# Latent attention scores as three products of high and low parts, with the rotary rows of the queries made as one tile

## The chip, the core and the metric

One core of one Trainium2 chip runs the whole program in one launch. The metric is the device time of that launch in microseconds (us), lower being better. Three runs of the kernel before took 2322.37, 2323.30 and 2323.84 us; the median is 2323.3 us.

## What is computed

A decoder trunk of two layers over 1024 tokens with 1024 channels. Each layer has a mixer of three head groups (a state-space scan, latent attention, attention in a window of 128) whose outputs go through one projection, and then a gated channel mixer. The change touches the latent attention, which has 4 heads with 64 plain and 32 rotary rows each:

```
def apply_rope(x, cos, sin):
    x1, x2 = jnp.split(xf, 2, axis=-1)
    return jnp.concatenate([x1 * cos - x2 * sin, x1 * sin + x2 * cos], axis=-1)

def mla_mixer(p, q_norm_g, w_uq, kv_norm_g, w_ukv, cos, sin):
    cq, ckv, k_rope = jnp.split(p, [MLA_Q_RANK, MLA_Q_RANK + MLA_KV_RANK], axis=-1)
    qh = (rmsnorm(cq, q_norm_g) @ w_uq).reshape(bsz, s, MLA_HEADS, MLA_NOPE + MLA_ROPE)
    q_nope, q_rope = jnp.split(qh, [MLA_NOPE], axis=-1)
    q_rope = apply_rope(q_rope, cos, sin)
    kv = (rmsnorm(ckv, kv_norm_g) @ w_ukv).reshape(bsz, s, MLA_HEADS, MLA_NOPE + MLA_V)
    k_nope, v = jnp.split(kv, [MLA_NOPE], axis=-1)
    k_rope = apply_rope(k_rope[:, :, None, :], cos, sin)
    qf, kf = [q_nope, q_rope], [k_nope, k_rope shared by the heads]
    return causal_block_attention(qf, kf, v, 1.0 / math.sqrt(MLA_NOPE + MLA_ROPE))
```

## The kernel before

Activations lie with channels on the partitions and the 1024 tokens along the free axis, all in SBUF. Every engine has its own instruction list, and semaphores with fixed counts tie the lists together; the order is written out by hand. A layer runs in stages: input projection with the scan woven in (tiles `hHi`, `hLo`, weights `wHi`, `wLo`), the latent projections, the attention units, the output projection, the channel mixer. The large projections already work with "high and low parts": an fp32r copy (hi) of a float32 tile and the rest (lo), multiplied as hi by hi, lo by hi and hi by lo into one bank (lines 1083, 1143, 1513, 1528). The small ones and all of the attention are float32 matmuls.

**Latent projections** (from line 1296). TensorE makes one bank of 128 rows for each of the four heads from the weights `wuq`: 64 plain rows, 32 rotary rows (`a`) and the same 32 rows with halves exchanged (`b`). The helper `mm` issues float32 matmuls of up to 512 columns. ScalarE copies the plain rows, scaled, to `qh` (`mlaQ`, line 1861); VectorE makes the rotary rows of each head with three instructions on 32 partitions (lines 2371, 2372, 2374) from the table `cs`. Then TensorE makes the key rows of two heads at a time (line 1311), which ScalarE copies to `kh` (`mlaK`, line 1868), and the values (line 1318), copied to `vt` (`mlaV`, line 1871). The rotary key rows lie in `misc`; four transfers on ScalarE's queue (line 1865) put them into rows 64 to 95 of each `kh`.

**Attention units.** 32 units follow, 24 of latent attention ("m": a block of 128 queries, of two heads while at most 512 keys are seen and of one head after that) and 8 of the window ("s"). For unit u TensorE does `transposes(u)`, `scores(u + 2)`, `values(u - 1)`; VectorE masks the scores and takes their least value in `least(u)` (lines 2394, 2395), after copying half of the transposed probabilities (line 753); ScalarE takes the exponentials (line 1893 for "m", 1888 for "s") and copies the other half. `scores(0)` and `scores(1)` are the two halves of the first block. Banks 0 and 1 hold scores in turn, bank 2 transposes, bank 3 the outputs.

**Beside it.** GpSimd multiplies next layer's modulation weights (`ada_products`, lines 1616 to 1621) in the first layer, fed through two `raw` buffers by the queue of SP (`load_ada`, line 785); then it normalises the scan's output (`scan_normed`, lines 1653, 1655), of which ScalarE makes `ssdHi` (line 1922) at units 21, 23, 25 and 26. SP's queue also loads the weights and, late in the units, half of x back from DRAM (`xtail`, lines 866, 868).

## Time and profile before

| | us |
|---|---|
| median of 3 runs | 2323.3 |
| the profiled execution, its own time | 2323.07 |
| its span, first to last instruction | 2321.2 |
| TensorE busy (share of the span) | 2262.2 (97%) |
| VectorE busy | 1629.5 (70%) |
| ScalarE busy | 1098.5 (47%) |
| GpSimd busy | 1021.0 (44%) |
| granted TensorE clock, mean | 0.991 |

The profile lists each engine's instructions with line, tiles, start and duration. A float32 matmul shows as two records, each with its own weight load; an fp32r matmul shows as one. The end of a matmul is modelled, so what a stream of them costs is read from the distance between starts. The chain of work that ended last is followed back from the last instruction to whatever released each step. Layer 0 has its latent projections at 305.6 to 326.6 us and its attention units until 438.5 us; layer 1 the same some 1133.6 us later. These 133 us in each layer are what the change touches.

### The profile page before, as it was taken

How to read it: one execution, taken by the hardware profiler on the slowest of the kernel's cores; microseconds unless marked ns; L12 is line 12 of the kernel's file. 1: busy time of each engine (PE TensorE's matmuls, PEld its weight loads, DVE VectorE, ACT ScalarE, POOL GpSimd, SP SyncE). 2: the span in 40 equal slices, each digit the busy share in tenths (PEclk: the TensorE clock that was granted, in tenths of full speed). 3: DMA queues.
4: the chain of work that ended last, by engine and by line, in shares of the span. 5: the costliest groups of instructions: out<-in, count | busy, mean ns of one | idle time of the engine just before them, and what ended most of it. 6: DMA issues, size and time to landing. Idle time of an engine off the chain costs nothing.

```text
span 2321.2 us, 30787 instructions
## 1 busy us (share of the span) xinstructions
PE 2262.2 (97%) x11305; PEld 1832.5 (79%) x11305; DVE 1629.5 (70%) x2096; ACT 1098.5 (47%) x1813; POOL 1021.0 (44%) x660
## 2 busy tenths in 40 slices
PE   6999999999999999999999999999999999999998
PEld 5887866787788888888878787668878888888887
DVE  7885468449866676778888744772796767667886
ACT  5355547434444444444543464762454444444445
POOL 3222377345987777300012124043389777760000
PEclk7999999999999999999999999999999999999999
DMA  8732223342333333477456131014323333347763
GB/s 315 283 125 76 75 68 105 110 136 64 103 116 97 118 96 110 159 282 252 148 216 244 55 84 49 3 40 160 117 67 102 114 91 114 91 135 258 256 208 114
DMA packets 266789, 310.83 MB, mean 134 GB/s; under 512 B 30893, under 2 KB 185312, under 8 KB 265615
## 3 DMA queue, kind: packets, MB, share of 16 engines
q1 hardware_dynamic: 265231, 306.87, 40.5%
q8 instruction: 91, 1.49, 0.3%
q10 hardware_dynamic: 688, 1.18, 0.2%
q0 software_dynamic: 720, 0.81, 0.1%
q14 instruction: 59, 0.48, 0.1%
HBM read 246.27 MB, written 61.49 MB: 133 GB/s over the span
## 4 chain that ended last, share of the span: by engine, by line
PE 84%; DVE 7%; issue 2%; ACT 2%; DMA 1%; POOL 1%; SPq 1%; DVEq 0%; ACTq 0%; POOLq 0%
PE bank L1513 31%; PE bank L1083 18%; PE bank L1528 17%; PE bank L1143 6%; PE bank L1344 1%; PE bank L1376 1%; PE bank L1304 1%; DVE hLo L2167 1%; PE bank L1404 1%; SPq L527 1%; DVE xT L2161 1%; DMA raw<-in_ffn_w_up_dram 1%; PE bank L1233 1%; DMA adaw<-in_ada_w_dram 1%; ACT swaProb L1888 1%
## 5 line engine op out<-in xcount | busy, mean ns | idle before, releaser
L1003 POOL TENSOR_TENSOR wLo<-raw,wHi 128x1024 fp32r<-128x1024 f32 x66 | 162.5, 2463 | 405.7 <-ACT wHi L1005 405.7
L1706 POOL TENSOR_TENSOR prodLo<-comb,prodHi 128x512 fp32r<-128x512 f32 x160 | 234.3, 1471 | 122.7 <-ACT prodHi L1045 122.7
L1513 PE MATMUL bank<-tHi,prodHi 128*128 128x512 f32 x640 | 250.4, 391 | 6.1 <-DVE tLo L2558 4.1
L1513 PE MATMUL bank<-tHi,prodLo 128*128 128x512 f32 x640 | 249.7, 390 | 0.0
L1513 PE MATMUL bank<-tLo,prodHi 128*128 128x512 f32 x640 | 249.5, 390 | 0.0
L1528 PE MATMUL bank<-gateHi,downHi 128*128 128x512 f32 x616 | 240.3, 390 | 0.0
L1528 PE MATMUL bank<-gateHi,downLo 128*128 128x512 f32 x616 | 239.7, 389 | 0.0
L1528 PE MATMUL bank<-gateLo,downHi 128*128 128x512 f32 x616 | 239.7, 389 | 0.0
L1045 ACT ACTIVATE prodHi<-comb 128x512 fp32r<-128x512 f32 x160 | 100.5, 632 | 249.1 <-PE bank L1513 229.3
L2503 DVE SCALAR_TENSOR_TENSOR ub<-bank,ffp,ub 128x1023 f32<-128x1023 f32 x88 | 112.8, 1282 | 141.9 <-ACT ub L1974 140.3
L1513 PE MATMUL bank<-hHi,prodHi 128*128 128x512 f32 x480 | 187.2, 390 | 6.4 <-POOL prodLo L1706 3.8
L1513 PE MATMUL bank<-hHi,prodLo 128*128 128x512 f32 x480 | 186.8, 389 | 0.0
L1513 PE MATMUL bank<-hLo,prodHi 128*128 128x512 f32 x480 | 186.8, 389 | 0.0
L1083 PE MATMUL bank<-hHi,wHi 128*128 128x512 f32 x576 | 184.8, 402 | 0.0
L1083 PE MATMUL bank<-hLo,wHi 128*128 128x512 f32 x576 | 178.2, 391 | 0.0
L1083 PE MATMUL bank<-hHi,wLo 128*128 128x512 f32 x576 | 177.4, 389 | 0.0
L1005 ACT ACTIVATE wHi<-raw 128x1024 fp32r<-128x1024 f32 x66 | 69.6, 1057 | 220.4 <-PE bank L1083 145.1
L1706 POOL TENSOR_TENSOR prodLo<-raw,prodHi 128x512 fp32r<-128x512 f32 x120 | 165.4, 1406 | 0.0
L1513 PEld LDWEIGHTS bank<-tHi,prodHi 128*128 128x128 f32 x640 | 120.5, 188 | 33.2 <-DVE tLo L2558 4.9
L1513 PEld LDWEIGHTS bank<-tHi,prodLo 128*128 128x128 f32 x640 | 120.5, 188 | 25.1
L1513 PEld LDWEIGHTS bank<-tLo,prodHi 128*128 128x128 f32 x640 | 120.6, 188 | 24.9
L1528 PEld LDWEIGHTS bank<-gateHi,downHi 128*128 128x128 f32 x616 | 115.6, 188 | 24.5 <-issue 0.8
(414 smaller groups left out, 5352.7 us busy)
## 6 DMA issues: line engine op xcount, KB each, us to landing
raw<-in_ffn_w_up_dram SPq DMA_DIRECT2D x88, 512.0 KB, 4.8
gateRaw<-gateOut SPq DMA_DIRECT2D x154, 256.0 KB, 4.2
adaE<-in_ada_w_dram SPq DMA_DIRECT2D x64, 512.0 KB, 6.5
gateOut<-gateSums SPq DMA_DIRECT2D x22, 1024.0 KB, 5.6
raw<-in_w_in_dram SPq DMA_DIRECT2D x34, 512.0 KB, 4.0
downRaw<-in_ffn_w_down_dram SPq DMA_DIRECT2D x66, 256.0 KB, 3.7
raw<-in_w_out_dram SPq DMA_DIRECT2D x28, 512.0 KB, 3.9
downCols<-in_ffn_w_down_dram SPq DMA_DIRECT2D x24, 512.0 KB, 3.6
```

The source lines that it names most:

```text
L527: sp.dma_start(adaw[i][:], ada_w[0, k * P:(k + 1) * P, g * D:(g + 1) * D]).then_inc(s[f"mod_loaded{i}"], 16)
L1003: eng.tensor_tensor(lo[:], raw[slot][:], fview(hi[:]), ALU.subtract).then_inc(s["split_lo"], 1)
L1005: eng.activation((early_hi if n in (N_OUT0, N_PRE + 2) else third_hi if n == 2 else wHi[slot])[:], raw[slot][:], ACT.Copy).then_inc(s["spl ...
L1045: act.activation(sHiW[idx][:], product_source(js, idx), ACT.Copy).then_inc(s["us_hi"], 1)
L1083: last = mm(half(pair, hf), w(k), r(k)[:, HALF * hf:HALF * (hf + 1)], start=first and q == 0, stop=last_k and q == 2)
L1143: last = mm(o, w[n % 2][:, k * P:(k + 1) * P], r(k)[:, cols], start=first and q == 0, stop=last_k and q == 2)
L1233: last = mm(o, xd[:, h, :], Mt[g][:, q, :], start=True, stop=True)
L1304: last = mm(half(h, hf), wuq[:, k, h, :], cq[:, k, HALF * hf:HALF * (hf + 1)], start=k == 0, stop=k == 1)
L1513: last = mm(o, w[idx][:, c0], moving(idx, kp, hi), start=kp == 0 and q_ == 0, stop=kp == 3 and q_ == 2)
L1528: last = mm(down_bank(p, m), w[ring(n)][:, m * P:(m + 1) * P], g[ring(n)][:], start=i == 0 and q == 0, stop=i == NK - 1 and q == 2)
L1706: pool.tensor_tensor(sLoW[idx][:], product_source(js, idx), fview(sHiW[idx][:]), ALU.subtract).then_inc(s["us_lo"], 1)
L2503: dve.scalar_tensor_tensor(out=y[:, d:T], in0=bank[2 * q + b][:, 0:T - d], scalar=ffp[:, col:col + 1], in1=y[:, d:T], op0=ALU.mult, op1=AL ...
```

## The change

- `mm` of `scores` for latent units becomes three fp32r matmuls into the same columns: `qHi` by `kHi`, `qHi` by `kLo`, `qLo` by `kHi`.
- ScalarE makes `kHi` and `qHi` (fp32r) where it made `kh` and `qh`; VectorE makes `kLo` and `qLo` as the rest, one instruction of 64x1024 for each head.
- `wuq` is laid out anew: tile 0 holds the 32 rotary rows of all four heads, tile 1 the exchanged halves, tiles 2 and 3 the plain rows of two heads each. The rotary arithmetic is done once for 128 partitions (`queryRope`), with tables `cosFour` and `sinFour`, which are written to DRAM once at the start (`csOut`, 8 stores) and loaded in each layer by SP when the input projection has ended.
- `queryRopeHi` (ScalarE) and `queryRopeLo` (VectorE) are put into rows 64 to 95 of `qHi` and `qLo` by 8 transfers on SP's queue, `keyRopeHi` and `keyRopeLo` into those of `kHi` and `kLo` by 8 on ScalarE's.
- TensorE's order of the projections: keys first, then the two rotary tiles, the values, and the two plain query tiles last.
- In the first layer SP issues the loads of modulation weights from the third on only behind the query transfers; the first two wait behind the tables.
- `rstdAll` moves and is spread by two transfers of 512 KB in place of one of 1024 KB. The load of the second half of `xtail` also waits for the last `scores`.

The diff, cut to what is spoken of below:

```diff
@@ SP, start of the program
             load_win(sp, w_in[0:1], 1, 1, s["next_loaded1"])
+            sp.wait_ge(s["rope_sin"], 2)
+            for t in range(2):
+                for h in range(MLA_H):
+                    sp.dma_start(cs_out[t, 32 * h:32 * h + 32, :], cs[64 + 32 * t:96 + 32 * t, :]).then_inc(s["cs_stored"], 16)
+            sp.wait_ge(s["cs_stored"], 128)
@@ SP, in each layer
+            def load_rope_tables():
+                sp.wait_ge(s["pack_used"], nth("pack_used", N_WIN))
+                for t, dst in enumerate((cosT, sinT)):
+                    sp.dma_start(dst[:], cs_out[t]).then_inc(s["uproj_loaded"], 16)
+            def place_query_rope():
+                sp.wait_ge(s["mp_kv"], nth("mp_kv", 6))
+                for h in range(MLA_H):
+                    sp.dma_start(fview(qHi[h][64:96, :]), fview(qrHi[32 * h:32 * h + 32, :])).then_inc(s["k_rope"], 16)
+                sp.wait_ge(s["mp_q"], nth("mp_q", 8))
+                sp.wait_ge(s["mp_full"], nth("mp_full", 6))
+                for h in range(MLA_H):
+                    if h == 0:
+                        sp.wait_ge(s["k_rope"], nth("k_rope", 16 * 12))
+                    if h == 2:
+                        sp.wait_ge(s["mp_full"], nth("mp_full", 8))
+                    sp.dma_start(fview(qLo[h][64:96, :]), fview(qrLo[32 * h:32 * h + 32, :])).then_inc(s["k_rope" if h < 2 else "uproj_loaded"], 16)
...
+                    load_rope_tables()
+                    if onward:
+                        load_ada(range(2))
+                    place_query_rope()
                 if n == N_OUT0 and onward:
-                    load_ada()
+                    load_ada(range(2, ADA_PACKS))
@@ TensorE
+            for t in range(2):
+                pe.wait_ge(s["mp_q"], nth("mp_q", 5 + t))
+                query_tile(2 + t, 2 + t)
             def scores(u):
                 if u < 2:
-                    pe.wait_ge(s["mp_kv"], nth("mp_kv", 6 + 2 * u))
+                    pe.wait_ge(s["mp_kv"], nth("mp_kv", 9 + 2 * u))
+                    pe.wait_ge(s["mp_q"], nth("mp_q", 10 + 2 * u))
+                    if u == 0:
+                        pe.wait_ge(s["k_rope"], nth("k_rope", 16 * 14))
+                    else:
+                        pe.wait_ge(s["uproj_loaded"], nth("uproj_loaded", 16 * 14))
...
-                            last = mm(bank[u % 2][:, q * HALF + a:q * HALF + b], qh[h][0:96, i * BLK:n], kh[h][0:96, a:b], start=True, stop=True)
+                            mm(o, qHi[h][0:96, i * BLK:n], kHi[h][0:96, a:b], start=True, stop=False)
+                            mm(o, qHi[h][0:96, i * BLK:n], kLo[h][0:96, a:b], start=False, stop=False)
+                            last = mm(o, qLo[h][0:96, i * BLK:n], kHi[h][0:96, a:b], start=False, stop=True)
@@ ScalarE, the last of its copies
+            for h in range(MLA_H):
+                act.wait_ge(s["mp_full"], nth("mp_full", 7 + h // 2))
+                A(qHi[h][0:64, :], rows_of(2, h), ACT.Copy, scale=-MLA_SCALE).then_inc(s["mp_kv"], 1)
@@ VectorE, the last of its instructions ahead of least(0)
+            for h in range(MLA_H):
+                dve.wait_ge(s["mp_kv"], nth("mp_kv", 8 + h))
+                dve.scalar_tensor_tensor(out=qLo[h][0:64, :], in0=bank[2 + h // 2][64 * (h % 2):64 * (h % 2) + 64, :], scalar=-MLA_SCALE,
+                                         in1=fview(qHi[h][0:64, :]), op0=ALU.mult, op1=ALU.subtract).then_inc(s["mp_q"], 1)
```

TensorE's list from the end of the input projection to the first scores of layer 0, before. `cq` and `ckv` are the normalised latents, `mlaQ` and `mlaK` the heads.

```order
L1304 MATMUL bank0<-cq_71,wuq_127 128x512 x4
L1304 MATMUL bank1<-cq_71,wuq_127 128x512 x4
L1304 MATMUL bank2<-cq_71,wuq_127 128x512 x4
L1304 MATMUL bank3<-cq_71,wuq_127 128x512 x4
L1311 MATMUL bank0<-ckv_72,wukv_128 128x512 x2
L1311 MATMUL bank1<-ckv_72,wukv_128 128x512 x2
L1318 MATMUL bank2<-wukv_128,ckv_72 128x256 x4
L1318 MATMUL bank3<-wukv_128,ckv_72 128x256 x4
L1344 MATMUL bank0<-mlaK0_120,mlaQ0_116 128x128
```

And now, with line numbers of the changed kernel:

```order
L1351 MATMUL bank0<-ckv_72,wukv_143 128x512 x2
L1351 MATMUL bank1<-ckv_72,wukv_143 128x512 x2
L1346 MATMUL bank2<-cq_71,wuq_142 128x512 x4
L1346 MATMUL bank3<-cq_71,wuq_142 128x512 x4
L1361 MATMUL bank0<-wukv_143,ckv_72 128x256 x4
L1361 MATMUL bank1<-wukv_143,ckv_72 128x256 x4
L1346 MATMUL bank2<-cq_71,wuq_142 128x512 x4
L1346 MATMUL bank3<-cq_71,wuq_142 128x512 x4
L1391 MATMUL bank0<-mlaKHi0_120,mlaQHi0_116 128x128
L1392 MATMUL bank0<-mlaKLo0_128,mlaQHi0_116 128x128
L1393 MATMUL bank0<-mlaKHi0_120,mlaQLo0_124 128x128
```

The number of projection matmuls is the same; the last thing ahead of the scores is now a query tile, where it was the values.

VectorE's list between the scan's last chunk and `least(0)` (whose first instruction is the mask by `band`), before, of the last two heads:

```order
L2371 SCALAR_TENSOR_TENSOR ropeTmp_126<-bank2,cs_66 32x1024
L2372 SCALAR_TENSOR_TENSOR bank2<-bank2,cs_66 32x1024
L2374 TENSOR_TENSOR mlaQ2_118<-bank2,ropeTmp_126 32x1024
L2371 SCALAR_TENSOR_TENSOR ropeTmp_126<-bank3,cs_66 32x1024
L2372 SCALAR_TENSOR_TENSOR bank3<-bank3,cs_66 32x1024
L2374 TENSOR_TENSOR mlaQ3_119<-bank3,ropeTmp_126 32x1024
L2394 TENSOR_TENSOR bank0<-bank0,band_259 128x2x128
```

And now, from the key's rest on (the rest of heads 1 and 2 of the keys stands between, in the same form):

```order
L2429 TENSOR_TENSOR keyRopeLo_133<-misc_70,keyRopeHi_132 32x1024
L2434 TENSOR_TENSOR mlaKLo0_128<-bank0,mlaKHi0_120 64x1024
...
L2434 TENSOR_TENSOR mlaKLo3_131<-bank1,mlaKHi3_123 64x1024
L2439 SCALAR_TENSOR_TENSOR queryRope_136<-bank2,cosFour_134 128x1024
L2441 SCALAR_TENSOR_TENSOR ropeTmp_141<-bank3,sinFour_135 128x1024
L2443 TENSOR_TENSOR queryRope_136<-queryRope_136,ropeTmp_141 128x1024
L2445 TENSOR_TENSOR queryRopeLo_137<-queryRope_136,queryRopeHi_138 128x1024
L2448 SCALAR_TENSOR_TENSOR mlaQLo0_124<-bank2,mlaQHi0_116 64x1024
...
L2448 SCALAR_TENSOR_TENSOR mlaQLo3_127<-bank3,mlaQHi3_119 64x1024
L2469 TENSOR_TENSOR bank0<-bank0,band_275 128x2x128
```

Twelve instructions became thirteen, and the last of them now follows ScalarE's copy of the last head of the last projection tile.

## Rows read from the trace of the kernel before

**Rows 1.** The page: busy us of each engine, share of the span, instructions.
```profile
PE 2262.2 (97%) x11305; PEld 1832.5 (79%) x11305; DVE 1629.5 (70%) x2096; ACT 1098.5 (47%) x1813; POOL 1021.0 (44%) x660
```

**Rows 2.** Chain that ended last, units of both layers: start, us, what (records).
```profile
329.49 0.88 PE bank L1344 x4
...
371.00 1.08 PE bank L1344 x4
...
432.36 1.72 PE bank L1344 x4
...
1463.10 0.88 PE bank L1344 x4
...
1560.72 1.72 PE bank L1344 x4
```

**Rows 3.** Timeline, layer 0's latent projections: start, us, engine, line, tiles [idle before].
```profile
305.64 13.97 PE L1304 MATMUL bank<-cq,wuq 128*128 128x512 f32 x32 [0.29 <-issue]
...
309.35 1.02 ACT L1861 ACTIVATE mlaQ<-bank 64x1024 f32<-64x1024 f32 x1 [2.90 <-PE bank L1304]
309.35 1.23 DVE L2371 SCALAR_TENSOR_TENSOR ropeTmp<-bank,cs 32x1024 f32<-32x1024 f32 x1 [4.54 <-PE bank L1304]
...
326.62 1.06 PE L1344 MATMUL bank<-mlaK,mlaQ 96*128 96x128 f32 x8
...
327.27 0.43 DVE L2394 TENSOR_TENSOR bank<-bank,band 128x256 f32<-128x256 f32 x1 [2.60 <-PE bank L1344]
```

**Rows 4.** The same timeline, two weight loads for each of two fp32r products.
```profile
300.57 0.41 PEld L1083 LDWEIGHTS bank<-hLo,wHi 128*128 128x128 f32 x2
...
301.03 0.41 PEld L1083 LDWEIGHTS bank<-hHi,wLo 128*128 128x128 f32 x2
```

**Rows 5.** Chain that ended last, layer 0: float32 matmuls of one column (16 records).
```profile
340.54 1.88 PE bank L1351 x16
```

**Rows 6.** Stretches, layer 1: busy us of the engines, clock, DMA share, GB/s.
```profile
1446.00:1447.00 1.00, 1.00 (x3) 0.38 (x2) 0.90 (x2) 0.62 (x1) 1.00 (x1) 1.00 0.62 131
1447.00:1448.00 1.00, 1.00 (x4) 0.48 (x3) 1.00 (x1) 0.40 (x1) 0.92 (x2) 1.00 0.06 16
```

**Rows 7.** Everything on mlaK: ns min/median/max, first and last start in us.
```profile
L1865 ACTq DMA_DIRECT2D mlaK<-misc x8: 527/610/619, 309.4 to 1444.8; - x8
```

**Rows 8.** Timeline of GpSimd and of ScalarE's first ssdHi, layer 0.
```profile
324.50 1.89 POOL L1618 TENSOR_TENSOR raw<-raw,cact 128x1024 f32<-128x1024 f32 x1
...
378.25 1.89 POOL L1618 TENSOR_TENSOR raw<-raw,cact 128x1024 f32<-128x1024 f32 x1 [5.17 <-DMA raw<-in_ada_w_dram]
...
393.59 1.96 POOL L1655 TENSOR_TENSOR xbc<-xbc,prm 128x1024 f32<-128x1024 f32 x1
...
401.73 1.04 ACT L1922 ACTIVATE ssdHi<-xbc 128x1024 fp32r<-128x1024 f32 x1
```

**Rows 9.** DMA issues, 295 to 470: KB each, median us to landing.
```profile
raw<-in_ada_w_dram SPq DMA_DIRECT2D x14, 512.0 KB, 3.9
```

**Rows 10.** Timeline of SP's queue, start of the program and layer 0's units.
```profile
25.00 1.97 SPq L453 DMA_DIRECT2D raw<-in_w_in_dram  x1
45.38 3.93 SPq L802 DMA_DIRECT2D adaE<-in_ada_w_dram  x8
...
435.15 0.34 SPq L866 DMA_DIRECT2D xT<-xtail  x1
```

**Rows 11.** Stretches of layer 0, columns of rows 6: first units, and a fallen clock.
```profile
328.00:330.00 2.00, 0.94 (x6) 0.85 (x6) 1.21 (x4) 1.97 (x11) 2.00 (x2) 1.00 0.18 25
...
332.00:334.00 2.00, 1.12 (x12) 0.95 (x12) 1.29 (x4) 1.93 (x10) 2.00 (x2) 1.00 0.02 6
...
408.00:411.00 3.00, 3.00 (x26) 2.28 (x24) 1.97 (x3) 1.19 (x2) 3.00 (x2) 0.50 0.02 5
```

**Rows 12.** Line L1344 alone in layer 0's units: us, PE busy, PEld busy, clock.
```profile
326.60:438.40 111.80, 34.80 (x96) 15.80 (x95) 0.98 0.29 91
```

More of the change, by code:

```diff
@@ L294, in build @@
     R = [at["h"] + 4 * K * i for i in range(16)]
-    qh = [place(f"mlaQ{h}", [P, T], F32, R[h]) for h in range(4)]
-    kh = [place(f"mlaK{h}", [P, T], F32, R[4 + h]) for h in range(4)]
+    qHi = [place(f"mlaQHi{h}", [P, T], F32R, R[h]) for h in range(4)]
+    kHi = [place(f"mlaKHi{h}", [P, T], F32R, R[4 + h]) for h in range(4)]
+    qLo = [place(f"mlaQLo{h}", [P, T], F32R, E[e]) for h, e in enumerate((4, 7, 5, 6))]
+    kLo = [place(f"mlaKLo{h}", [P, T], F32R, X4 + 4 * K * h) for h in range(4)]
+    krHi = place("keyRopeHi", [P, T], F32R, E[3])
+    krLo = place("keyRopeLo", [P, T], F32R, E[4])
+    cosT = place("cosFour", [P, T], F32, R[13])
+    sinT = place("sinFour", [P, T], F32, R[14])
+    qr = place("queryRope", [P, T], F32, R[10])
+    qrLo = place("queryRopeLo", [P, T], F32R, R[10])
+    qrHi = place("queryRopeHi", [P, T], F32R, R[12])
     vt = place("mlaV", [P, NB, 256], F32, R[8])
@@ L317, in build @@
     rstd_row = place("rstdRow", [2 * NB, P], F32, at["f"] + 16 * K)
-    rstd_all = place("rstdAll", [P, 2, T], F32, X4)
+    rstd_all = [place(f"rstdAll{g}", [P, T], F32, E[13 + 2 * g]) for g in range(2)]
     bt = place("Btok", [P, 2, P], F32, at["f"] + 4 * K)
@@ L770, in load_pack, with load_ada @@
                     sp.dma_start(raw[n % 2][:].rearrange("p (k m) -> p k m", k=KT), w[:, :, m * P:(m + 1) * P]).then_inc(sem, 16)
-            def load_ada():
-                for r in range(ADA_PACKS):
+            def load_ada(rs):
+                for r in rs:
                     j, k = divmod(r, KT)
@@ L794, in spread_rstd @@
                 sp.wait_ge(s["sd_row_stored"], nth("sd_row_stored", 16))
-                sp.dma_start(rstd_all[:].rearrange("p g (b l) -> p (g b) l", b=NB), rstd_out.to_broadcast([P, 2 * NB, P])).then_inc(s["sd_spread"], 16)
+                for g in range(2):
+                    sp.dma_start(rstd_all[g][:].rearrange("p (b l) -> p b l", b=NB), rstd_out[:, NB * g:NB * g + NB, :].to_broadcast([P, NB, P])).then_inc(s["sd_spread"], 16)
             def load_early(j, ks, n):
@@ new lines, in _, with rows_of, value_copy @@
+            A(krHi[64:96, :], misc[64:96, :], ACT.Copy).then_inc(s["rope_dve"], 1)
+            def rows_of(first, h):
+                return bank[first + h // 2][64 * (h % 2):64 * (h % 2) + 64, :]
+            def value_copy(u):
+                act.wait_ge(s["mp_full"], nth("mp_full", 5 + u))
+                A(vt[:, 4 * u:4 * u + 4, :], bank[u][:].rearrange("p (b d) -> p b d", b=4), ACT.Copy).then_inc(s["mp_kv"], 1)
+            for h in range(MLA_H):
+                act.wait_ge(s["mp_full"], nth("mp_full", 1 + h // 2))
+                A(kHi[h][0:64, :], rows_of(0, h), ACT.Copy).then_inc(s["mp_kv"], 1)
@@ new lines, in _ @@
+            act.wait_ge(s["rope_dve"], nth("rope_dve", 5))
+            for h in range(MLA_H):
+                act.dma_start(fview(kHi[h][64:96, :]), fview(krHi[64:96, :])).then_inc(s["k_rope"], 16)
+            act.wait_ge(s["sd_sq"], nth("sd_sq", 1))
+            for h in range(MLA_H):
+                act.dma_start(fview(kLo[h][64:96, :]), fview(krLo[64:96, :])).then_inc(s["k_rope"], 16)
+            value_copy(0)
+            act.wait_ge(s["mp_q"], nth("mp_q", 7))
+            A(qrHi[:], qr[:], ACT.Copy).then_inc(s["mp_kv"], 1)
```

89 lines of the change are left out of this document (44 added, 45 removed).

## Prediction

> **What bounds the kernel.** I read the page's busy times first: TensorE is busy for 97% of the span [rows 1], so the kernel is bound by it nearly everywhere, and a change elsewhere is worth what it does to TensorE's list. Then I read the chain of work that ended last in the two stretches that the change touches. In the latent projections the chain is TensorE alone, from 305.64 to 326.6 us, without a gap: 32 records of the query tiles in 13.97 us, then keys and values, and the first scores start at 326.62 [rows 3]. In the units it alternates: where the scores stand on it, the chain shows pieces of L1344, 12 in layer 0 and 11 in layer 1, of which the first, one narrow and the last are shown [rows 2]; their sum over both layers is 33.4 us (17.4 and 16.0). Between them the chain runs through ScalarE's exponentials and VectorE's copies and minima as well as the other matmuls. All of L1344 costs more than that: 24, 8, 8 and 8 matmuls of 512, 384, 256 and 128 columns in each layer at 0.86, 0.65, 0.43 and 0.265 us (below) are 31.4 us, and 34.8 us by busy time with its modelled ends [rows 12]. So about half of the time in scores is on the chain.
>
> **The price of a product.** 32 float32 records of 512 columns take 13.97 us with a last end of 0.59, so one starts every 0.43 us and one matmul (two records) costs 0.86 us [rows 3]. Two fp32r matmuls of 512 columns start 0.46 us ahead of the next two, 0.23 us each [rows 4]; three products cost 0.68 us. That is 0.18 us less for each 512 columns, 21%. For 384 and 256 columns I take the same ratio. For 128 columns no fp32r row exists. From below: a float32 record with one column takes 1.88 / 16 = 0.117 us [rows 5], which is the weight load, and a product of 128 columns can hardly be quicker: three cost 0.35 us. From above: if fp32r lost its advantage when narrow, each product would cost a whole float32 matmul of 128 columns, 2 x 0.13 = 0.265 us (8 records in 1.06 us) [rows 3], three 0.80 us. Before, such a score cost 0.265 us, so the narrow one loses 0.09 to 0.53 us. I take the lower end, since the type's price per column at 512 is the nearest thing the trace has.
>
> **Gain in the units.** Taking work from a chain cannot save more than that work's share of it. All 23 pieces at 21% give 33.4 x 0.21 = 6.9 us for both layers, and that is the ceiling; the pieces of 512 alone (ten of 1.72 to 1.73 us) give 3.6 of it. Where a piece shrinks, the copy or exponential beside it comes next: at 328 to 334 us ScalarE and VectorE are as busy as TensorE or busier [rows 11]. I take three quarters, 5.0 us, and keep 3.5 and 6.9 as ends.
>
> The Trainium skill, page FP8 and Floating Point Precision, section TensorE Precision Notes, says that true FP32 makes four passes through the array. Three products against four passes would save 25% and not 21%, a ceiling of 8.4 us in place of 6.9; the records at 0.43 and 0.23 us carry a little more than passes, and the sum goes by them.
>
> **Loss ahead of the units.** TensorE's work in the projections is the same: 32 records of query tiles, 8 of keys, 16 of values, and it should still end at about 326.7. What changes is what follows it. Before, the last tile was the values, which the scores do not need. Now it is the query tile of heads 2 and 3, and behind it come ScalarE's copies to `qHi` and VectorE's rest to `qLo`. Step by step in layer 0, starting from 305.64: keys of heads 0 and 1 are there at 307.6 and of 2 and 3 at 309.3; rotary tiles at 312.8 and 316.2; values at 318.1 and 320.1; plain query tiles at 323.5 and 327.0 (0.27 us from the last start to the reader, as from 309.08 to 309.35 [rows 3]). ScalarE, 1.02 us each: the two last `qHi` from 327.0 to 329.05. VectorE, 1.24 us each (1.23 for the nearest row [rows 3]): the two last `qLo` end at 330.6, and `least(0)` stands behind them on its list. Before, `least(0)` started at 327.27 [rows 3]. So the units start 3.35 us later, in both layers: +6.7 us. `scores(1)`, which waits for the same `qLo`, starts at 330.65 and takes 6 x 0.12 = 0.7 us; `least(0)` takes 0.9, so it is just hidden.
>
> What stands ahead of that on ScalarE and VectorE is covered. VectorE: rest of the rotary key 307.5 to 308.7, four `kLo` to 313.7, three rotary instructions to 318.7 (the second waits for its tile at 316.2), `queryRopeLo` 320.2 to 321.4, idle until 324.6. Should an instruction with both operands in SBUF take twice as long beside GpSimd, there are 3 us of slack at 321 to 324. ScalarE: 1.0 us for the rotary key, four `kHi` to 311.6, eight transfer issues of 0.61 us [rows 7] to 316.6, value copy to 319.1, `queryRopeHi` to 320.2, value copy to 321.2, `qHi` 0 and 1 to 325.6.
>
> **The transfers.** The four key transfers of 128 KB before: the last is issued at 1444.8 [rows 7], data moves until 1446.7 (0.62 of 1446 to 1447, 0.06 after it [rows 6]), 1.9 us. The same for SP's: `qHi` issued at 320.3 to 321.7 lands by 324; `qLo` 0 and 1 issued at 324.2 land by 326.5; `qLo` 2 and 3 lie where `cq` was and wait for the last query tile, which reads it; they are issued at 327.1 and 327.5 and land by 329.5, 1.1 us before VectorE is ready. So the transfers cost nothing; each us that they take beyond 3 costs one in each layer. Tables: 1 MB, issued when the input projection ends at 304.6, two loads at 3.9 us each one behind the other [rows 9], 309 to 311, needed at 313.7. Nothing.
>
> **Queues moved.** The loads of modulation weights from the third on wait for the query transfers: issued at 328 instead of 320, landed at 332. GpSimd wanted the third at 324.50 and falls 7.5 us behind. At 378.25 it waited 5.17 us for a load anyway [rows 8], which returns most of that; about 3.3 us remain. Its first normalised tile is done at 395.5 + 3.3 = 398.9, and ScalarE asks for it at 401.73 [rows 8]. Hidden, with 2.9 us to spare, more as ScalarE itself is later. The wait for the last scores ahead of `xtail`: the last one on the chain ends at 434.1 [rows 2], the load was issued after 435.15 [rows 10]. Nothing. At the start SP stores 1 MB between 30 and 45 us, behind the load issued at 25.00, and its next issue was at 45.38 [rows 10]; the bytes queue behind the weights that the chain waits for. Nothing; up to 3 us if they go side by side.
>
> **Sum.** +6.7 - 5.0 = +1.7 us on the profiled execution's own 2323.07, which is 0.2 under the median of the runs: 2325.0 us against 2323.3. Measurement here tells about 0.2%, 4.65 us, from no change; so I call it no change, leaning to slower.
>
> **Rivals.**
> A, narrow fp32r is dear: at 0.265 us a product `scores(1)` takes 1.6 us and keeps `least(1)` back by 0.9 in each layer, and the two pieces of 1.08 us on the chain (640 columns, so 128 among them [rows 2]) grow by 0.4 rather than shrink. Together +2.7: 2327.7. For it: no fp32r matmul under 512 columns in the kernel. Against: nothing in the trace.
> B, slower: the clock falls in the lull that the wait makes. Between 326.7 and 332.4 TensorE now has about 1.4 us of work, the 12 narrow products, where before the scores of the second block were in there too. At 408 to 411 the granted clock stood at 0.5, 3 us at 1.2 GHz, the lower of its two levels [rows 11]. Work on the chain then takes twice as long, 1.5 us lost for one such fall; one in each layer gives +3.0: 2328.0. It decides from a single fall on, since the chain has no slack there. Against: at 328 to 334 it was busy for barely half of the time and kept its clock [rows 11]. The Trainium skill (TensorE: Matmul & The Clock Gate, What's actually happening) says that the throttled state is the default and activity releases it; a lull of this length is what the rule warns of, and the fall at 408 agrees with it.
> C, all of the ceiling is realised, and the fall at 408 does not recur (-1.5): 2323.3 + 6.7 - 6.9 - 1.5 = 2321.6.
> D, faster: the chain view hides that scores bind everywhere, and the whole of 2 x 31.4 us shrinks by 21%, -13.2: 2323.3 + 6.7 - 13.2 = 2316.8. Against: a chain has one longest path.
>
> **Chances.** Forecast 0.47 (own range 2322.5 to 2327.5), A 0.22, B 0.18, C 0.08, D 0.05. Slower by over 0.2% is above 2327.9: 45% of A, half of B, 0.08 for A and B together or with late transfers: 0.27. Faster is D and little else: 0.06. Same: 0.67. The range takes in C on one side and A and B, with a us of late transfers, on the other: 2320.5 to 2331.
>
> **What the profile will show.** Right if the first mask of `least(0)` starts 3.4 us later after the projections' first matmul than 21.6 us, if it is released by `qLo` and not by a transfer, if L1391 to L1393 start 0.23 us apart at 512 columns, and if the units then take 2 to 3 us less than 111.2 us in each layer. A: 128-wide products more than 0.2 us apart. B: a clock under 1 at 330 to 340. Wrong if transfers are what the first scores wait for, if GpSimd's delay reaches `ssdHi`, or if the start of the program moves.

## The result, and the profile after

| | before | after |
|---|---|---|
| median of 11 runs each, us | 2323.3 | 2328.9 |
| lowest to highest, us | 2320.45 to 2326.31 | 2325.34 to 2333.15 |
| profiled execution, its own time, us | 2323.07 | 2325.66 |
| its span, us | 2321.2 | 2323.9 |
| mean granted clock of that execution | 0.991 | 0.987 |

The ratio is 1.0025, with a 95% interval of 1.0017 to 1.0032: the change costs 5.8 us (3.9 to 7.4). The interval lies above 1, so the kernel is slower; it has the 0.2% that I had called no change inside it, so it is not shown to be slower by more than that. The profiled execution lies near the lower end of its kernel's runs, and its 2.6 us is less than half of the difference of the medians.

The page of after, busy time of the engines, beside [rows 1]:

```profile
PE 2262.4 (97%) x11401; PEld 1855.4 (80%) x11401; DVE 1634.5 (70%) x2098; ACT 1102.4 (47%) x1817; POOL 1026.2 (44%) x660
```

TensorE is as busy as it was (2262.4 against 2262.2 us), though its scores got cheaper. That is the first hint: at half clock a narrow matmul takes nearly twice as long. The landmarks of the two traces (first matmul of the latent projections, first mask of `least(0)`, first matmul of the output projection, end of the span) divide the 2.7 us:

| stretch | before | after | difference |
|---|---|---|---|
| start to the projections of layer 0 | 305.64 | 305.93 | +0.29 |
| projections to `least(0)`, layer 0 | 21.63 | 24.45 | +2.82 |
| `least(0)` to the output projection, layer 0 | 111.12 | 109.12 | -2.00 |
| from there to the projections of layer 1 | 1000.85 | 1000.10 | -0.75 |
| projections to `least(0)`, layer 1 | 21.63 | 24.78 | +3.15 |
| `least(0)` to the output projection, layer 1 | 105.88 | 106.05 | +0.17 |
| from there to the end | 754.45 | 753.47 | -0.98 |

The chain that ended last in after, where the projections of layer 0 end (start, us, what), beside [rows 3]:

```profile
325.93 0.87 PE bank L1346 x2
326.80 0.02 issue
326.82 1.03 ACT mlaQHi L1933
327.85 0.02 issue
327.88 1.22 DVE mlaQLo L2448
329.09 0.03 issue
329.12 1.23 DVE mlaQLo L2448
330.35 0.03 issue
330.38 0.44 DVE bank L2469
```

TensorE's last query tile, one copy of ScalarE, two rests of VectorE, then the first mask: the path that I had worked out, 330.38 in place of 327.27. What came out otherwise is the clock. Stretches of before and then of after (columns as in [rows 6]; the first and third row are layer 0, the second and fourth layer 1):

```profile
329.00:340.00 11.00, 9.75 (x74) 6.67 (x76) 7.42 (x17) 7.78 (x33) 10.77 (x6) 1.00 0.42 136
1462.00:1473.00 11.00, 9.15 (x64) 6.11 (x64) 7.52 (x18) 7.93 (x35) 0.00 (x0) 1.00 0.00 0
```

```profile
329.00:340.00 11.00, 10.26 (x56) 8.64 (x56) 7.28 (x16) 4.56 (x21) 7.10 (x4) 0.53 0.50 155
340.00:440.00 100.00, 94.73 (x915) 79.30 (x912) 75.70 (x131) 69.52 (x184) 79.53 (x37) 0.98 0.31 95
1462.00:1473.00 11.00, 9.22 (x59) 8.14 (x60) 7.92 (x16) 5.43 (x24) 0.00 (x0) 0.69 0.47 124
```

The granted clock stood at 1.2 GHz from 329.7 to 340.0 us, and from 1463.0 to 1469.8 in layer 1, with one more fall of 3.4 us in each layer, 10 to 14 us behind the end of the first: 13.7 and 10.2 us at half clock in all, where before had 3.4 and none. What TensorE did ahead of the first fall: nothing for 2.38 us, then the first five of six narrow products. The products themselves (timeline, layer 0; start, us, engine, line, tiles), first two narrow ones at full clock, two at half clock, then three wide ones at full clock:

```profile
329.30 0.28 PE L1392 MATMUL bank<-mlaKLo,mlaQHi 96*128 96x128 f32 x1
329.42 0.27 PE L1393 MATMUL bank<-mlaKHi,mlaQLo 96*128 96x128 f32 x1
...
331.13 0.41 PE L1391 MATMUL bank<-mlaKHi,mlaQHi 96*128 96x128 f32 x1
331.34 0.41 PE L1392 MATMUL bank<-mlaKLo,mlaQHi 96*128 96x128 f32 x1
...
425.85 0.48 PE L1391 MATMUL bank<-mlaKHi,mlaQHi 96*128 96x512 f32 x1
426.17 0.39 PE L1392 MATMUL bank<-mlaKLo,mlaQHi 96*128 96x512 f32 x1
426.40 0.40 PE L1393 MATMUL bank<-mlaKHi,mlaQLo 96*128 96x512 f32 x1
```

Starts lie 0.12 us apart for 128 columns and 0.23 for 512 behind the first; at half clock 0.21 for 128.

### The profile page after: what moved, and what is told of

It reads as the page before. It is cut to its first block, busy times and chain, and to the rows that moved or that the text cites. A ratio compares the mean times of both kernels' runs of the same rounds, so it can differ in the third digit from the quotient of the medians.

```text
span 2323.9 us, 31026 instructions
## 1 busy us (share of the span) xinstructions
PE 2262.4 (97%) x11401; PEld 1855.4 (80%) x11401; DVE 1634.5 (70%) x2098; ACT 1102.4 (47%) x1817; POOL 1026.2 (44%) x660
## 4 chain that ended last, share of the span: by engine, by line
PE 85%; DVE 7%; ACT 2%; issue 2%; DMA 1%; SPq 1%; POOL 1%; DVEq 0%; POOLq 0%; ACTq 0%
PE bank L1562 31%; PE bank L1127 18%; PE bank L1577 17%; PE bank L1187 6%; PE bank L1425 1%; PE bank L1346 1%; DVE hLo L2229 1%; ACT swaProb L1950 1%; PE bank L1453 1%; SPq L537 1%; DVE xT L2223 1%; DMA adaw<-in_ada_w_dram 1%; PE bank L1277 1%; DVE xT L2564 1%; DVE tLo L2633 1%
```

## The experiments

Theory: after's loss is a late start of the units plus a clock that falls behind the gap, against a small gain of the units. Rivals: the cheaper scores bring the fall by themselves; the fall costs nothing, since VectorE and ScalarE set the pace; scores bind everywhere. All ratios are against the kernel before, run on the same chip beside each. "Half clock" and the last two columns are what the trace of one execution showed in the two layers; ratio and mean clock are those of all runs (before: 0.9908 to 0.9912).

| | ratio (95%) | half clock, us, layers 0 / 1 | mean clock | projections to `least(0)`, us | units, us |
|---|---|---|---|---|---|
| before | 1 | 3.4 / 0 | 0.991 | 21.63 / 21.63 | 111.12 / 105.88 |
| after | 1.0025 (1.0017, 1.0032) | 13.7 / 10.2 | 0.9865 | 24.45 / 24.78 | 109.12 / 106.05 |
| e1 gap filled | 1.0014 (1.0004, 1.0024) | 6.8 / 10.3 | 0.9902 | 24.45 / 24.46 | 110.78 / 107.79 |
| e2 values last | 1.0016 (1.0008, 1.0025) | 10.2 / 10.2 | 0.9865 | 23.46 / 22.62 | 109.20 / 106.57 |
| e3 one product | 1.0005 (0.9996, 1.0015) | 20.5 / 17.1 | 0.9830 | 24.44 / 24.45 | 108.46 / 103.95 |
| e4 e2 and fills | 1.0007 (0.9998, 1.0016) | 3.4 / 3.4 | 0.9905 | 23.45 / 23.26 | 108.86 / 105.46 |
| e5 four products | 1.0044 (1.0031, 1.0058) | 10.2 / 10.2 | 0.9876 | 24.11 / 22.85 | 112.83 / 110.50 |
| e6 before, start late | 1.0043 (1.0031, 1.0055) | 6.8 / 10.2 | 0.9880 | 24.76 / 25.03 | 111.96 / 108.86 |
| e7 e4, earlier low part | 1.0003 (0.9994, 1.0011) | 0 / 0 | 0.9905 | 23.25 / 23.26 | 108.28 / 104.34 |
| e8 earlier transfers | 1.0006 (0.9997, 1.0015) | 6.8 / 3.4 | 0.9897 | 22.83 / 22.84 | 109.77 / 105.32 |
| e9 e8 without fills | 1.0011 (1.0003, 1.0020) | 17.1 / 6.8 | 0.9877 | 22.83 / 22.86 | 112.27 / 106.10 |
| e10 e8, gap filled | 0.9998 (0.9988, 1.0008) | 6.8 / 0 | 0.9908 | 23.34 / 23.36 | 110.47 / 104.81 |

**e1, the gap filled.** On after:

```diff
             for t in range(2):
                 pe.wait_ge(s["mp_q"], nth("mp_q", 5 + t))
                 query_tile(2 + t, 2 + t)
+            pe.wait_ge(s["mp_kv"], nth("mp_kv", 7))
+            for i in range(3):
+                mm(half(0, i % 2), ident[:], svt[:, 4 * (i % 2):4 * (i % 2) + 4, :], start=True, stop=True)
...
                 last.then_inc(s["un_s"], 1)
+                if u == 0:
+                    mm(half(1, 0)[:, 0:256], ident[:], svt[:, 0:2, :], start=True, stop=True)
```

> Three float32 matmuls of 512 columns (2.58 us) stand ahead of scores(0) in each layer, in the gap in which TensorE only waits, and one of 256 columns ahead of scores(1); nothing reads their results. All waits stay as they are, so the units cannot start earlier. Theory (the lull drops the clock, and the narrow work after it runs at half speed on the path): the stretch at half clock from 329.5 to 339.5 us in layer 0 and from 1463 to 1469.5 us in layer 1 is gone, first mask of least(0) within 0.3 us of 330.4, and the time falls from 2328.9 by 3 to 6 us, to 2323 to 2326; the spread of the runs, 8 us now, falls to that of the kernel before. Rival (at half clock TensorE has slack there, VectorE and ScalarE set the pace): the clock is full and the time stays at 2328 to 2330. Second rival (the fp32r products themselves, not the lull, bring the fall): the clock still falls at 330.

The start stayed (24.45 us), the fall at 330 was gone in layer 0, and in layer 1 it came 4.5 us later against the projections (1468.5). Stretches of e1, layer 0 and layer 1:

```profile
329.00:340.00 11.00, 8.77 (x75) 6.85 (x75) 8.62 (x19) 6.70 (x31) 7.60 (x4) 1.00 0.49 149
...
1462.00:1473.00 11.00, 9.95 (x55) 6.82 (x54) 7.55 (x15) 6.24 (x24) 0.00 (x0) 0.80 0.55 145
```

The ratio fell from 1.0025 to 1.0014, 2.6 us, a little under the 3 to 6 expected, though work was added; the two intervals overlap, so by itself this does not show that the fall is worth time. The trace of e1 (an execution of 2329.0 us, slow for e1) shows it in layer 0: by the mask of the eighth unit after's units were 1.96 us behind those of before, e1's 0.25. Its units as a whole came out longer than after's (110.78 and 107.79 us), mostly since its clock fell at other places instead: at 410 us in layer 0, where before lost 1.6 us too and after none, and from 1468.5 in layer 1, where it was 3.0 us behind at the eighth unit. The spread of the runs (2322.8 to 2333.5) did not shrink as expected.

**e2, values last.** On after; the counts of the semaphores follow:

```diff
             for u in range(2):
-                pe.wait_ge(s["mp_kv"], nth("mp_kv", 2 * u + 2))
-                pe.wait_ge(s["mp_q"], nth("mp_q", 2 * u + 2))
+                pe.wait_ge(s["mp_q"], nth("mp_q", 5 + u))
...
-            for t in range(2):
-                pe.wait_ge(s["mp_q"], nth("mp_q", 5 + t))
-                query_tile(2 + t, 2 + t)
```

(ahead of the values now stands `query_tile(2 + t, t)`, into banks 0 and 1.)

> The plain query tiles go into banks 0 and 1 ahead of the values, the values come last into banks 2 and 3 as in the kernel before; mlaQLo1 moves to other memory, since the latent tile that it shared is now read to the end. The last query tile ends at about 323.3 us, ScalarE's last mlaQHi at 325.4, VectorE's last mlaQLo at 327.5, SP's last transfer lands at about 329. Theory (the wait for the last query tile is the loss): least(0) starts at 327.6 to 328.5 in place of 330.4, no half clock at 330, and both layers together give back 4 to 5.6 us of late start and 3 us or more of the clock: 2319 to 2322, faster than both kernels. Rival (the last transfer of a low part becomes what scores(0) waits for): start at 329 to 329.5, clock still falling in one layer, 2324 to 2327. Rival (the gain in the units is nothing): 2323 to 2324.

The start came 1.0 and 2.2 us earlier, and a transfer ended the wait (timeline of e2; idle before, releaser):

```profile
328.22 0.30 PE L1389 MATMUL bank<-mlaKHi,mlaQHi 96*128 96x128 f32 x1 [1.71 <-DMA mlaQLo<-queryRopeLo]
```

Half clock did not go: 329.1 to 339.3 and 1462.3 to 1472.5. The time gained 2 us (again with overlapping intervals), not 7. This is the first rival of its expectation: 1.7 us of the gap was left in layer 0 and 0.9 in layer 1, and the fall came behind it all the same.

**e3, one product.** On after:

```diff
-                            mm(o, qHi[h][0:96, i * BLK:n], kHi[h][0:96, a:b], start=True, stop=False)
-                            mm(o, qHi[h][0:96, i * BLK:n], kLo[h][0:96, a:b], start=False, stop=False)
-                            last = mm(o, qLo[h][0:96, i * BLK:n], kHi[h][0:96, a:b], start=False, stop=True)
+                            last = mm(o, qHi[h][0:96, i * BLK:n], kHi[h][0:96, a:b], start=True, stop=True)
```

> The products with a low part are left out of the latent scores, so the scores are less exact than the reference's; everything else, the low parts and their transfers too, is still made. It takes two thirds of the score time away, 33 us of TensorE (2 x 31.4 x 0.79 x 2/3). Theory (scores are on the chain for about half of their time, and other work comes next): 11 to 17.6 us less than after, 2311 to 2318. Rival D (scores bind everywhere): 30 to 33 us less, 2296 to 2299. Rival (VectorE and ScalarE set the units' pace already, so that the score time hardly matters): under 8 us less, above 2321. With less work in the first units the clock may fall for longer, which would take some us back.

33 us less work for TensorE gave 4.6 us by the ratios (1.0025 to 1.0005). Neither half nor all of the score time comes back: the third line of the expectation held. The clock can be part of it, 37.6 us at half speed in the two layers against 23.9 in after, falls at 407, 431, 1547 and 1560 us included, where after had none.

**e4, fills in e2**, **e5, a fourth product in e2:**

```diff
+            pe.wait_ge(s["mp_kv"], nth("mp_kv", 10))
+            for i in range(2):
+                mm(half(2, 0), ident[:], svt[:, 4 * (i % 2):4 * (i % 2) + 4, :], start=True, stop=True)
...
+                if u == 0:
+                    pe.wait_ge(s["mp_kv"], nth("mp_kv", 11))
+                if u < 6:
+                    mm(half(3, 0)[:, 0:256], ident[:], svt[:, 0:2, :], start=True, stop=True)
```

```diff
-                            last = mm(o, qLo[h][0:96, i * BLK:n], kHi[h][0:96, a:b], start=False, stop=True)
+                            mm(o, qLo[h][0:96, i * BLK:n], kHi[h][0:96, a:b], start=False, stop=False)
+                            last = mm(o, qLo[h][0:96, i * BLK:n], kLo[h][0:96, a:b], start=False, stop=True)
```

> The order of e2 (values last), with matmuls that nothing reads in TensorE's waits: two float32 ones of 512 columns (1.72 us) between the values and scores(0), one of 256 columns (0.43 us) behind each of scores(0) to scores(5), 4.3 us in each layer. The waits are those of e2. Theory (TensorE is too idle in the first units since the scores are cheaper, and the clock falls for that): no half clock between 329 and 340 us and between 1462 and 1472.5 us, where e2 showed 10.2 us of it in each layer; these units then take as long as before, and the time falls by 3 to 6 us against e2's 2325.3, to 2319.5 to 2322.5. Rival (the fall costs nothing, since ScalarE and VectorE set the pace there): the clock is full and the time stays within 1 us of 2325.3. Rival (the fall does not hang on how busy TensorE is there): half clock at 330 as in e2.

> The order of e2, and the low-by-low product is made as well, so that each score takes four fp32r products, 0.92 us for 512 columns, a little more than the float32 matmul of the kernel before (0.86). Theory (what the cheaper scores save comes back as half clock): fewer us of half clock than e2's 20.4 in the two layers, 0 to 10, and a time within 2 us of e2's 2325.3 although TensorE has 16.5 us more to do (2 x 31.4 x 0.79 / 3). Rival (score time is on the path for half of its length and the clock falls regardless): 6 to 8 us slower than e2, 2331 to 2334.

Fills of 4.3 us in each layer kept the clock where e2 had lost it (e4, layer 0 and layer 1):

```profile
329.00:340.00 11.00, 10.68 (x82) 7.86 (x82) 8.11 (x18) 6.74 (x31) 8.05 (x4) 1.00 0.43 141
...
1462.00:1473.00 11.00, 10.42 (x76) 7.81 (x75) 7.63 (x16) 5.92 (x25) 0.00 (x0) 1.00 0.46 121
```

and the ratio went from 1.0016 to 1.0007, 2.1 us, again less than the 3 to 6 expected and within the two intervals. e5 refuted what I had expected of it: 16.5 us more of scores cost 6.5 us by the ratios, as its rival said, and the half clock stayed at 20.4 us. More TensorE work inside the scores does not fill the gap ahead of them. Read with e3, score time does not seem to have one price: added to three products it costs 40% of its length (6.5 of 16.5), taken away from them it returns 14% (4.6 of 33). Each of the two times has 3 to 4 us of uncertainty, so the ratios alone barely tell the prices apart. The units of the traces say the same: 3.6 and 3.9 us longer in e5 than in e2 (46%), 0.7 and 2.1 us shorter in e3 than in after (8%), though with another clock in each.

**e6, the kernel before with a late start:**

```diff
+            for i in range(2):
+                act.wait_ge(s["mp_kv"], nth("mp_kv", 10 + i))
+                n = 4 - 2 * i
+                A(vt[:, 4:4 + n, :], bank[3][:, 0:256 * n].rearrange("p (b d) -> p b d", b=n), ACT.Copy).then_inc(s["mp_kv"], 1)
...
                         pe.wait_ge(s["mp_q"], nth("mp_q", 12))
+                        pe.wait_ge(s["mp_kv"], nth("mp_kv", 12))
```

> The kernel before, float32 scores and all, with two copies more on ScalarE (the last half of the values again, 1.0 and 0.6 us), for which scores(0) waits: TensorE then has nothing to do from 326.6 to about 329.5 us, as in after (2.4 us there), and each layer's units start 2.8 to 3 us late. Nothing else is changed, so what the float32 scores do behind such a gap stands alone. Theory (the gap and the cheaper scores each lower TensorE's activity, and either can bring the fall): half clock appears behind the gap in at least one layer, and the time is 2322.5 + 5.8 for the late start + 2 to 4 for the clock: 2330 to 2332. Rival (only the cheaper scores bring the fall, dear ones keep the clock up): no half clock at 330 to 340 and at 1463 to 1473, 2328 to 2329. Rival (the units take up most of a late start, since other engines set their end): under 2326.

The float32 scores, untouched, lose the clock too when TensorE has waited ahead of them (e6, layer 0, layer 1):

```profile
329.00:340.00 11.00, 8.76 (x55) 6.73 (x56) 6.74 (x16) 5.86 (x26) 10.77 (x6) 0.84 0.45 139
...
1462.00:1473.00 11.00, 7.08 (x28) 5.47 (x27) 3.12 (x6) 7.86 (x18) 0.00 (x0) 0.79 0.00 0
```

Start +3.13 and +3.40 us, units +0.84 and +2.98: 10.35 us in the trace, 10.0 by the ratio. So a gap of this size is enough without any fp32r product, and a late start is paid in full and more. Layer 1 is also the cleanest price of the clock, as nothing but the late start differs from before: with 10.2 us at half clock the units were 2.82 us behind by the ninth mask, and stayed so to the end. In layer 0, 1.1 us were lost behind the gap and 0.84 were left at the end.

**e7, e8, e9, e10: an earlier start, with and without fills.** e7 on e4, e8 on e7 (the fill behind `scores(0)` goes too), e9 on e8 (it takes the fills behind the other scores away), e10 on e8 (the fill behind `scores(0)` comes back):

```diff
-                dve.wait_ge(s["mp_kv"], nth("mp_kv", 6 + h if h else 5))
                 if h == 1:
+                    dve.wait_ge(s["mp_kv"], nth("mp_kv", 6))
                     dve.tensor_tensor(qrLo[:], qr[:], fview(qrHi[:]), ALU.subtract).then_inc(s["mp_q"], 1)
+                dve.wait_ge(s["mp_kv"], nth("mp_kv", 6 + h if h else 5))
```

```diff
-                for h in range(MLA_H):
+                for h in range(2):
                     sp.dma_start(fview(qHi[h][64:96, :]), fview(qrHi[32 * h:32 * h + 32, :])).then_inc(s["cum_stored"], 16)
...
-            for i in range(2):
-                mm(half(2, 0), ident[:], svt[:, 4 * (i % 2):4 * (i % 2) + 4, :], start=True, stop=True)
...
                     A(qrHi[:], qr[:], ACT.Copy).then_inc(s["mp_kv"], 1)
+                    act.wait_ge(s["mp_kv"], nth("mp_kv", 6))
+                    for g in (2, 3):
+                        act.dma_start(fview(qHi[g][64:96, :]), fview(qrHi[32 * g:32 * g + 32, :])).then_inc(s["cum_stored"], 16)
```

```diff
+            mm(half(2, 0), ident[:], svt[:, 0:4, :], start=True, stop=True)
```

> e4 with one wait moved: VectorE's queryRopeLo no longer waits for ScalarE's second mlaQHi, only for queryRopeHi, so it starts 0.9 us earlier, and SP's transfers of low parts with it, for which scores(0) waited until 328.2 us in e2. Theory (each us of a later start costs one, and 1.6 to 1.8 us of late start were left in each layer of e4): least(0) starts 0.5 to 1.2 us earlier against the projections than in e4, 22.3 to 23 us behind their first matmul, and the time falls by 1 to 2.4 us, to a ratio of 0.9998 to 1.0003 against before. Rival (the last mlaQLo on VectorE is as late as the transfer): under 0.5 us. A ratio under 0.999 would say that the units gain more than the 1.8 us in each layer that the traces of after show from unit 9 on.

> e7 with the start of the units pulled forward: SP places only the first two high parts of the rotary rows, ScalarE's queue the other two, so SP's transfers of low parts are issued 1.0 us earlier, and nothing stands between the values and scores(0) any more. The matmuls that nothing reads are kept behind scores(1) to scores(5) alone (five of 256 columns). Theory (each us of start is one of the end, while the clock holds): scores(0) follows the values without a gap or within 0.5 us, least(0) 21.6 to 22.3 us behind the projections' first matmul (23.3 in e7, 21.6 before), and the time falls by 1.5 to 2.6 us, to a ratio of 0.9990 to 0.9996, so a little faster than before. Rival (scores(1) and its transfer, or ScalarE's copies, now come last): the mask of least(1) stays where it was in e7 and the time is within 0.5 us of e7.

> e8 without any matmul that nothing reads: no gap ahead of scores(0), but the cheap scores leave TensorE idle in the first units. Together with e6 (a gap, dear scores) it tells the two causes of the fall apart. Theory (the gap and the cheap scores each lower TensorE's activity): half clock still shows within the first 15 us of the units in at least one layer, and the time is 1 to 3 us above e8. Rival (only the gap brings the fall): the clock is full there in both layers, and the time equals e8's within 0.7 us.

> e8 with the gap ahead of scores(0), which was 1.08 us long there, filled by one float32 matmul of 512 columns (0.86 us) that nothing reads, and one of 256 columns behind scores(0) too. It has the early start of e8 and the steady clock of e7, and is the last try at a version that beats the kernel before. Theory: no half clock at 328 to 336 us, least(0) within 0.3 us of e8's 22.8 us behind the projections' first matmul, both e7's units at full clock (104.3 us in layer 1 from the first mask to the output projection) and e8's start: 0.5 to 1.5 us below e7 and e8, a ratio of 0.9996 to 1.0002; no change against before that can be measured. Rival (the fill delays what it should shelter): the time equals e7's within 0.5 us. A ratio under 0.9990 would overturn the account of 1.5 to 1.8 us gained in each layer.

The profiled execution of e7 has no half clock in either layer, and so it is my measure of the units; it is the fastest of e7's eleven, 2.9 us under their median (e7, layer 0, layer 1):

```profile
329.00:340.00 11.00, 10.42 (x83) 8.02 (x82) 8.16 (x18) 6.78 (x31) 8.75 (x5) 1.00 0.37 131
...
1462.00:1473.00 11.00, 10.42 (x81) 8.11 (x80) 7.91 (x18) 7.68 (x33) 0.00 (x0) 1.00 0.18 47
```

Its start gained only 0.2 us in layer 0 and nothing in layer 1, less than the 0.5 at which its rival began, though the low part was made earlier: TensorE came to `scores(0)` straight from the two fills, without idle time, 3.3 us behind the issue of the transfer where e2 had needed 3.0, so the fills had become what stood in the way. e8 took them out, started 0.4 us earlier still, but behind a new gap, and the clock fell right behind it (timeline, then stretches of layer 0):

```profile
327.37 0.30 PE L1389 MATMUL bank<-mlaKHi,mlaQHi 96*128 96x128 f32 x1 [1.08 <-DMA mlaQLo<-queryRopeLo]
```

```profile
329.00:340.00 11.00, 11.00 (x65) 8.89 (x65) 6.47 (x15) 5.23 (x23) 10.01 (x5) 0.70 0.35 104
```

What the earlier start gave, the clock took; e8's rival time held, though by another way than its text said. e9, without fills, had 10.2 us of half clock at 330 in layer 0 and a mean clock of 0.9877 against 0.9897: its ratio is 1.2 us above e8's and its median 1.9, in the theory's 1 to 3 us but inside the two intervals. That cheap scores add to the fall is therefore likely but not settled, as both kernels keep a gap of 1.1 us. e10, with one matmul in the gap, starts 0.5 us later than e8 (0.3 was allowed), has the mean clock of before (0.9908) and the best ratio of all, 0.9998, as expected: level with before, not better. No version here beats it measurably.

Each step that took falls away (after to e1, e2 to e4, e9 to e8) gained 1 to 3 us by the ratios, and none of the three is clear of its intervals by itself. That a fall costs time rests on their agreement and on the traces, those of after and of e6 in layer 1 above all.

## Why the prediction was right and where it missed

The median (2328.9) lies in the range, but 3.9 us above the forecast, outside the forecast's own 2322.5 to 2327.5, and on the slower side of 0.2% by 1.0 us. Of the signs that I had named, the late start, its releaser `qLo` and the 0.23 us came; the units took 2.0 us less in layer 0 but 0.2 more in layer 1, and one sign of being wrong came too, as the first scores waited for a transfer. One term of the sum was mis-sized, another (the clock) was left out, and the rival that had it came true.

- **Late start, +3.35 in each layer:** measured +2.82 and +3.15. The mechanism is as told: a query tile last, `qHi`, `qLo`, then `least(0)`. It is paid in full, as e6 shows.
- **Gain in the units, 5.0 us, ends 3.5 and 6.9: mis-sized.** At full clock the units of e7 take 1.54 us less in layer 1; in layer 0 they take 2.84 less, of which 1.64 is before's fall at 408 [rows 11] (between the masks of units 24 and 26, e7 went from 0.88 us behind before to 0.76 ahead). That is 1.2 + 1.5 = 2.7 us, below my lower end, with e7's fills in it; after itself gained 1.84 us from unit 9 to the end of layer 1, with the clock full throughout. I took three quarters of the chain's share of the score time as what a cut returns. A chain tells what is on the path now. The reading that the copies and minima beside the scores lie close behind, so that part of each cut is lost, is argued from the chains and fits e3's 14%; no run makes those faster. In before the chain of layer 0 had scores here, and the late chain of after shows VectorE:

```profile
424.88 1.72 PE bank L1344 x4
...
429.75 1.72 PE bank L1344 x4
```

```profile
422.37 0.65 issue
423.01 0.17 DVE stat_s L2475
423.18 1.24 DVE swaLo L2492
424.41 0.47 DVE probT L768
424.88 1.14 DVE swaProb L2462
426.28 0.09 issue
```

- **Rival B, the clock in the lull, 0.18: it happened**, in both layers. I priced it at 1.5 us each. In the profiled execution the units lost 0.8 (2.00 against e7's 2.84) and 1.7 us (+0.17 against -1.54) to it, and taking falls away was worth 2.6 us in e1 and 2.1 in e4. The sum of 2.5 us comes near my 3.0 by luck: I had one fall of 3 us in each layer and each us on it costing half a us, and there were 23.9 us at half clock, most of which cost nothing. So the chance was too low, and the step that work on the chain has no slack there was wrong. My argument against it, that TensorE had kept its clock at half of its time busy [rows 11], compared a stretch in which it never stopped for long with one in which it stood still for 2.4 us. The Trainium skill (TensorE: Matmul & The Clock Gate, What's actually happening) says that activity releases the throttled state, and the early units of e1's layer 0, e4 and e6 agree with it: fills kept the clock, a gap lost it. The fall at 408, which I had put under the same rule, is not such a case: from 400.0 to 408.5 us TensorE was busy for 7.86 of 8.5 us in before, never idle for more than 0.64, with 16 one-column matmuls and the window scores just ahead of the fall.
- **Rival A, narrow fp32r dear: refuted.** 0.12 us apart at 128 columns, my lower end of 0.117. But the 21% that I took for 384 and 256 columns was too much: 0.17 and 0.12 us apart make 0.52 against 0.65 (20%) and 0.36 against 0.43 (16%), and at 128 columns three products cost 0.36 against 0.265. By these distances TensorE's scores shrink by about 10 us in both layers (an estimate), not 13.2.
- **Rivals C and D: refuted.** e3 leaves out 33 us of scores and gives 4.6 us; D would have asked for all of it. The fall at 408 did not recur in after's profile (C's half), and that saved 1.6 us; it did recur in e1, e3, e5, e6, e9 and e10, so its absence was chance.
- **The price of a product at 512 columns:** 0.23 us, as read.
- **Transfers cost nothing: half right.** They did not set `least(0)`, which `qLo` released. But `qLo` 0 and 1 were issued at 326.19, not 324.2, since SP's four issues ahead of them took 2.49 us and their landing was waited for as well. `scores(0)` started at 329.17, 3.0 us behind that issue, while the rest that the profile names as its releaser (`mlaQLo` of head 1) had long been done; in e2 the same distance (325.21 to 328.22) is put down to the transfer. With 0.9 us for `scores(0)` it would have let the mask start at 330.1; the slack that I gave as 1.1 us was 0.3. So the first scores did wait for a transfer, which I had named as a sign of being wrong, and only the mask behind them did not.
- **VectorE's list:** the sum of `queryRope` took 3.02 us, not 1.22; the slack of 3 us at 321 to 324 covered it, as foreseen.
- **GpSimd 3.3 us behind, 2.9 to spare: off.** It was 7.3 us behind at its first normalising instruction (398.45 against 391.17), since it waited for four loads, 12.0 us in all, where I had one wait return most of the delay. ScalarE still asked later (405.07 against 402.95), because it was itself 3.3 us late, and the third tile was ready at 420.64, the very moment it was wanted. ScalarE went from one instruction to the next there without idle time. Hidden, by luck rather than by margin:

```profile
332.74 1.89 POOL L1667 TENSOR_TENSOR raw<-raw,cact 128x1024 f32<-128x1024 f32 x1 [4.96 <-DMA raw<-in_ada_w_dram]
...
385.33 1.89 POOL L1667 TENSOR_TENSOR raw<-raw,cact 128x1024 f32<-128x1024 f32 x1 [4.32 <-DMA raw<-in_ada_w_dram]
...
401.06 1.89 POOL L1704 TENSOR_TENSOR xbc<-xbc,prm 128x1024 f32<-128x1024 f32 x1
...
418.75 1.89 POOL L1704 TENSOR_TENSOR xbc<-xbc,prm 128x1024 f32<-128x1024 f32 x1
```

- **Start of the program:** +0.29 us here, but the projections start at 305.19 to 306.17 in the ten experiments, of which nine have the same stores. Nothing.

The account of the profiled executions: 5.97 (late starts) - 2.7 (units at full clock) + 2.5 (clock) - 1.64 (the fall at 408 absent) + 0.29 - 1.73 (the stretches behind the units) = 2.7, the difference of the spans. The clock's share there is e7's difference, so the 2.5 is not measured independently of the 2.7. The last term I have not explained; e6, which is before's code outside the attention, shows both signs of it (1.3 us more between its units of layer 0 and the projections of layer 1, with 6.8 us at half clock that before's trace lacks there, and 0.9 us less behind its units of layer 1). That the median lies 3 us further up stays open: over after's runs a lower clock goes with a longer time (0.984 in the slowest), but the profiled execution and the median run show the same 0.987. So 3 of the 5.6 us between the medians are accounted for by no trace.

## What to carry to other kernels

When an operation is made cheaper on the engine that is busy for 97%, look at what the engines beside it do in the same microseconds before pricing the gain by its share of the chain; test a cut in both directions, by more work and by less, as the two can have different prices (here about 40% and 14%). Order the last steps ahead of a latency-bound stretch so that TensorE ends with work whose result is not wanted at once (here the values), since a wait of 1 to 3 us there was followed by a stretch at 1.2 GHz in every version without fills, and where it made the start late, cost that as well. If the wait cannot be avoided, one or two matmuls whose result is not read kept the clock here, but put in only as many as fit: those of e7 delayed what they sheltered.

## What the runs showed that I had not expected

- A small difference of the mean clock hides much: 0.991 against 0.987 is, summed from 60 to 2270 us, 6.8 us at half clock in before's profile and 27.3 in after's.
- A sum of two float32 tiles of 128x1024 in SBUF on VectorE took 3.02 us in both layers beside GpSimd, which was in the same kind of work then; `queryRopeLo`, of the same shape, took 1.22 us in layer 1 with GpSimd idle and 1.71 in layer 0 with it busy. Lines of after, ns min/median/max:

```profile
L2443 DVE TENSOR_TENSOR queryRope<-queryRope,ropeTmp x2: 3016/3016/3017, 317.8 to 1451.4; 128x1024 f32<-128x1024 f32 x2
...
L2445 DVE TENSOR_TENSOR queryRopeLo<-queryRope,queryRopeHi x2: 1224/1468/1711, 321.9 to 1455.6; 128x1024 fp32r<-128x1024 f32 x2
```

- Such a rest or sum behaves as if it waited for the instruction of GpSimd that it meets, and not as if it ran more slowly: in e7 a rest of 128x256 on VectorE took 2.54 us from 1540.27 to 1542.81, beside one instruction of GpSimd from 1540.16 to 1542.54; the same form took 0.40 us at 1559.06 with GpSimd idle. In layer 0, where GpSimd works through most of the units, how many of these rests are hit differs by execution (11 over 0.8 us in e1's units, 5 in after's), so a difference of 1 us or so between the units of two single traces can come from there. Layer 1 has two or three hits in each, and is the better layer to compare.

- Two transfers of 128 KB in SBUF have landed for their reader 3.0 us behind the first issue (e2, both layers), where for four key transfers I had read 1.9 us from the issue of the last [rows 6, 7].
